# Soft attention: queries and keys of two pairs held at once, and the scores two tiles ahead made last in a step

**Trace summary.** The page is one execution under the profiler, slowest core; times in us unless marked ns, Lnnn a source line. Parts: engine busy times, 40 slices in busy tenths (PEclk is TensorE's granted clock), DMA queues, the critical chain, the costliest instruction groups (busy, mean ns, idle before and its releaser), DMA issues. The chain is left out here.

```text
span 3729.2 us, 44333 instructions
## 1 busy us (share of the span) xinstructions
PE 3041.5 (82%) x14819; PEld 2482.7 (67%) x14819; DVE 1795.1 (48%) x2174; ACT 1327.9 (36%) x1926; POOL 301.9 (8%) x279
## 2 busy tenths in 40 slices
PE   3995568998839999993999378743996699999998
PEld 3783555666738888872888366623984488888776
DVE  2897662112439999984000534485335523332334
ACT  3123551111327888873211554320102422222232
POOL 0220000000021121112221001000000000000000
PEclk8997888999759999995999687655777799999999
DMA  2115002112149999984111102001002211111122
GB/s 78 36 49 182 1 1 57 45 34 72 59 139 408 412 412 412 412 338 163 45 40 34 60 15 49 9 0 23 1 1 85 74 50 45 47 52 36 45 99 76
DMA packets 239488, 391.19 MB, mean 105 GB/s; under 512 B 38609, under 2 KB 155400, under 8 KB 239400
## 3 DMA queue, kind: packets, MB, share of 16 engines
q1 hardware_dynamic: 218184, 339.08, 25.6%
q0 software_dynamic: 9392, 29.99, 2.4%
q10 hardware_dynamic: 11824, 21.00, 1.5%
HBM read 334.33 MB, written 55.68 MB: 105 GB/s over the span
## 5 line engine op out<-in xcount | busy, mean ns | idle before, releaser
L1550 DVE TENSOR_TENSOR e_w_lo<-e_ring,e_w_hi 128x1024 fp32r<-128x1024 f32 x384 | 446.5, 1216 | 48.1 <-ACT e_w_hi L1477 48.1
L1477 ACT CAST e_w_hi<-e_ring 128x1024 fp32r<-128x1024 f32 x384 | 377.8, 1050 | 38.0 <-PE banks L1407 22.9
L1879 PE MATMUL banks<-h_hi,u_w_hi 128*128 128x512 f32 x704 | 274.7, 390 | 10.6 <-DVE u_w_lo L1913 10.6
L1880 PE MATMUL banks<-h_lo,u_w_hi 128*128 128x512 f32 x704 | 274.4, 390 | 0.0
L1881 PE MATMUL banks<-h_hi,u_w_lo 128*128 128x512 f32 x704 | 274.3, 390 | 0.0
L1405 PE MATMUL banks<-e_w_hi,e_xT_hi 128*128 128x512 f32 x512 | 203.1, 397 | 0.0
L1407 PE MATMUL banks<-e_w_hi,e_xT_lo 128*128 128x512 f32 x512 | 200.2, 391 | 0.0
L1406 PE MATMUL banks<-e_w_lo,e_xT_hi 128*128 128x512 f32 x512 | 199.8, 390 | 0.0
L485 DVE SCALAR_TENSOR_TENSOR conv<-x_first,vectors,conv 128x1024 f32<-128x1024 f32 x120 | 183.8, 1532 | 9.0
L1879 PEld LDWEIGHTS banks<-h_hi,u_w_hi 128*128 128x128 f32 x704 | 132.6, 188 | 38.4 <-issue 11.0
L1880 PEld LDWEIGHTS banks<-h_lo,u_w_hi 128*128 128x128 f32 x704 | 132.6, 188 | 27.6
(11 more groups left out here) (526 smaller groups left out, 7039.7 us busy)
## 6 DMA issues: line engine op xcount, KB each, us to landing
e_ring<-in_w_gate_e_dram SPq DMA_DIRECT2D x128, 512.0 KB, 8.3
e_ring<-in_w_up_e_dram SPq DMA_DIRECT2D x128, 512.0 KB
e_ring<-in_w_down_e_dram SPq DMA_DIRECT2D x128, 512.0 KB, 5.4
yT<-in_ffn_w_up_dram SPq DMA_DIRECT2D x44, 512.0 KB, 3.9
expert_results<-nothing SPq DMA_DIRECT2D x1, 16384.0 KB, 50.9
expert_results<-e_y ACTq DMA_DIRECT2D x32, 512.0 KB, 7.9
fd_w<-in_ffn_w_down_dram SPq DMA_DIRECT2D x44, 256.0 KB, 2.6
z_w<-in_w_in_dram SPq DMA_DIRECT2D x19, 512.0 KB, 3.9
```

The lines of the kernel that those rows point to most:

```text
L1477: nc.scalar.copy(w_hi[:, part, :], experts.ring[:, slot, :]).then_inc(w_rounded, 1)
L1550: tt(w_lo[:, part, :], experts.ring[:, slot, :], w_hi[:, part, :].bitcast(F32), ALU.subtract).then_inc(w_split, 1)
L1879: nc.tensor.matmul(bank, w_hi[:, up, k, :], h_hi[:, k, tokens], start=(k == 0), stop=False)
L1880: nc.tensor.matmul(bank, w_hi[:, up, k, :], h_lo[:, k, tokens], start=False, stop=False)
```

**Starting point.**

| what | value |
| --- | --- |
| median of three executions | 3730.36 us (3711.61 to 3744.68) |
| the profiled execution | 3730.86 us, span 3729.2 us |
| PE busy | 3041.5 us, 82% of the span |
| DVE busy | 1795.1 us, 48% |
| ACT busy | 1327.9 us, 36% |
| POOL busy | 301.9 us, 8% |
| da attention in the trace | from 374.6 us to about 560 us |
| fx attention in the trace | from about 2103 us to about 2200 us |

**Reference program.**

```python
def block(args):                       # one tile of 128 queries
    qi, bi = args
    s = jnp.einsum("bqhcd,bkhcd->bhcqk", qi, k) * scale
    s = jnp.where(mask, s, -jnp.inf)
    p = jax.nn.softmax(s, axis=-1)
    a = p[:, :, 0] - lam * p[:, :, 1]
    return jnp.einsum("bhqk,bkhe->bqhe", a, v)
...
conv_out = conformer_conv(u_conv, ...)
attn_out = diff_attention(q, k, v, lam, ...)
merged = (gates[:, :, 0] * jnp.matmul(conv_out, w_conv_out[l])
          + gates[:, :, 1] * jnp.matmul(attn_out, w_attn_out[l]))
```

**Change tried.** In da (`bufs=2`) the split queries and keys have four slots in place of two, and a pair is split as one piece of 1,024 columns: the next pair's x = 0 at the end of step 3 and x = 1 at the end of step 5 of the pair before. In fx (`bufs=1`) the room and the two pieces stay. GpSimd now rounds the queries and subtracts for the keys; ScalarE rounds the keys, VectorE subtracts for the queries. In a step TensorE makes `scores(u + 1, 1)`, turns, weighs, and makes `scores(u + 2, 0)` last; in fx, but for the last two tiles of a pair, `scores(u + 2, 0)` comes ahead of the turning. VectorE begins a step with `combine(u)`. Turned weights of x = 1 (in fx only) are copied by VectorE. To make room, `conv` is stored to device memory ahead of da and loaded again in `merge_branches`, and one exponential of each unit of da lies in a free part of `qkv`.

```diff
+        @block.sync                                   # conv_norm
+        def _(sp):
+            for c in range(CT):
+                sp.wait_ge(opened, c + 1)
+                sp.dma_start(kept[c * P:(c + 1) * P], conv[:, c, :]).then_inc(saved, 16)
...
-    pieces = ((0, 2 * P), (2 * P, S))
+    pieces = ((0, S),) if bufs == 2 else ((0, 2 * P), (2 * P, S))
...
+        @block.gpsimd
+        def _(pool):
+            def split_keys(i, piece, x):
+                cols = slice(*pieces[piece])
+                if i >= bufs and piece == 0:
+                    pool.wait_ge(scored, last_score(i - bufs, x))
+                nc.gpsimd.tensor_copy(q1[own(x), slot(i, x), cols], q_tiles[own(x), i, cols]).then_inc(q_made, 1)
+                pool.wait_ge(k_made, 2 * made(i, piece, x) - 1)
+                nc.gpsimd.tensor_tensor(k2[own(x), slot(i, x), cols], k_tiles[own(x), i, cols], k1[own(x), slot(i, x), cols].bitcast(F32),
+                                        ALU.subtract).then_inc(k_split, 1)
+
+            pool.wait_ge(filled, 1)
...
             for u, (i, t) in enumerate(units):                     # PE
-                ahead = u + 1 if u + 1 < len(units) else None
-                if t < NT - 1:
-                    scores(ahead, 0)
-                    scores(ahead, 1)
+                if u + 1 < len(units):
+                    scores(u + 1, 1)
+                if u + 2 < len(units) and bufs == 1 and t < NT - 2:
+                    scores(u + 2, 0)
                 turn_weights(u)
                 if u:
                     weigh(u - 1)
-                if t == NT - 1 and ahead:
-                    scores(ahead, 0)
-                    scores(ahead, 1)
+                if u + 2 < len(units) and (bufs == 2 or t >= NT - 2):
+                    scores(u + 2, 0)
...
             for u, (i, t) in enumerate(units):                     # ACT
-                if t < NT - 1:
-                    exps(u + 1, 0)
-                    keep_turned(u)
-                    exps(u + 1, 1)
-                    continue
-                if i + 1 < pairs:
-                    round_off(i + 1, 0)
+                if bufs == 1 and t == NT - 1 and i + 1 < pairs:
+                    for x in range(2):
+                        round_off(i + 1, 0, x)
+                if u + 1 < len(units):
+                    for x in range(2):
+                        exps(u + 1, x)
...
                 keep_turned(u)
+                if bufs == 2 and t in (3, 5) and i + 1 < pairs:
+                    round_off(i + 1, 0, t // 2 - 1)
...
             for u, (i, t) in enumerate(units):                     # DVE
-                if t < NT - 1:
-                    peaks(u + 1, 0)
-                    combine(u)
+                combine(u)
+                if u + 1 < len(units):
                     peaks(u + 1, 1)
-                    if u:
-                        finish(u - 1)
-                    continue
-                combine(u)
...
+                if u + 2 < len(units):
+                    peaks(u + 2, 0)
+                keep_turned(u)
+                if u:
+                    finish(u - 1)
...
+                if bufs == 2 and t in (3, 5) and i + 1 < pairs:
+                    split_queries(i + 1, 0, t // 2 - 1)
...
+                if c == 0:                                         # merge_branches
+                    sp.dma_start(conv[:], conv_kept.rearrange("(c p) n -> p c n", p=P)).then_inc(conv_landed, 16)
...
+                    pe.wait_ge(conv_landed, 16)
```

More of the change, by code:

```diff
@@ L488, in project_and_convolve, with conv_norm @@
     project_columns(K, "p", K.A["w_in"], h_hi, h_lo, units, slabs, vector=convolve)
-def conv_norm(K, conv):
+def conv_norm(K, conv, kept, saved):
     nc = K.nc
@@ L557, in group_norm_and_turn, with _ @@
         xn = K.sb(scope, f"{tag}_xn", [P, 2, width])
+        if saved is not None:
+            @block.sync
+            def _(sp):
+                sp.wait_ge(*saved)
         @block.scalar
@@ L675, in soft_attention @@
             for j0 in range(0, t + 1, 4):
[L676 to L679, removed]
+                counts[x] += 1
+                chunks.append((u, x, j0, min(4, t + 1 - j0), counts[x]))
+            last_chunk[u, x] = len(chunks), counts[x]
+    kept = [K.sem(f"{tag}_kept{x}") for x in range(outs)]
+    k_made, q_made, k_split, q_split, filled, scored, peaked, exped, combined, turned, weighed, finished = (K.sem(f"{tag}_{n}") for n in
+        ("k_made", "q_made", "k_split", "q_split", "filled", "scored", "peaked", "exped", "combined", "turned", "weighed", "finished"))
     decay_landed = K.sem(f"{tag}_decay_landed") if decay is not None else None
     with ExitStack() as scope, nc.Block() as block:
[L682 to L685, removed]
+        q1 = K.sb(scope, f"{tag}_q1", [P, 2 * bufs, S], F32R)
+        k1 = K.sb(scope, f"{tag}_k1", [P, 2 * bufs, S], F32R)
+        k2 = K.sb(scope, f"{tag}_k2", [P, 2 * bufs, S], F32R)
+        q2 = q1 if decay is None else K.sb(scope, f"{tag}_q2", [P, 2 * bufs, S], F32R)
         low = K.sb(scope, f"{tag}_low", [P, 2, NT])
@@ L701, in out_bank, with exps_of, slot, last_score @@
             return K.ps[:, 6 + u % 2, 0:outs * dv]
[L703 to L710, removed]
+        def exps_of(u, x):
+            return exps_room[u % 2][x][:, 0:units[u][1] + 1, :]
+        def slot(i, x):
+            return 2 * (i % bufs) + x
+        def last_score(i, x):
+            return 2 * (NT * i + NT - 1) + x + 1
+        def made(i, piece, x):
+            return 2 * NP * i + 2 * piece + x + 1
+        @block.gpsimd
[9 more added lines that the diff above has]
+            pool.wait_ge(filled, 1)
+            for i in range(pairs):
+                for piece in range(NP):
                     for x in range(2):
-                        if i:
-                            pool.wait_ge(scored, 2 * (NT * i - 1) + x + 1)
-                        pool.dma_start(k2[(1 - x) * HD:(1 - x) * HD + 2, x, :], decay[2 * i + x]).then_inc(decay_landed, 16)
+                        split_keys(i, piece, x)
+                        if decay is not None and piece == 0:
+                            pool.dma_start(k2[(1 - x) * HD:(1 - x) * HD + 2, slot(i, x), :], decay[2 * i + x]).then_inc(decay_landed, 16)
         @block.tensor
@@ L721, in scores @@
                 i, t = units[u]
-                if t in (0, 2):
-                    pe.wait_ge(lo_made, 4 * i + 2 * (t > 0) + x + 1)
+                if t == 0 or t == 2 and NP == 2:
+                    pe.wait_ge(k_made, 2 * made(i, t // 2, x))
+                    pe.wait_ge(k_split, made(i, t // 2, x))
+                    pe.wait_ge(q_split, made(i, t // 2, x))
                 if t == 0 and decay is not None:
@@ L731, in scores @@
                     keys = slice(b, min(b + HALF, n))
-                    mm(bank[:, keys], q1[:, x, queries], k1[:, x, keys], start=True, stop=False)
-                    mm(bank[:, keys], q2[:, x, queries], k2[:, x, keys], start=False, stop=(keys.stop < n))
+                    mm(bank[:, keys], q1[:, slot(i, x), queries], k1[:, slot(i, x), keys], start=True, stop=False)
+                    mm(bank[:, keys], q2[:, slot(i, x), queries], k2[:, slot(i, x), keys], start=False, stop=(keys.stop < n))
                 mm(bank[:, n - P:n], K.ident_r[:], K.causal_r[:], start=False, stop=True).then_inc(scored, 1)
             def turn_weights(u):
-                for c, (of, x, j0, count) in enumerate(chunks):
+                for c, (of, x, j0, count, _) in enumerate(chunks):
                     if of != u:
@@ L761, in weigh @@
                 last.then_inc(weighed, 1)
-            for x in range(2):
-                scores(0, x)
+            for u, x in ((0, 0), (0, 1), (1, 0)):
+                scores(u, x)
             for u, (i, t) in enumerate(units):
-                ahead = u + 1 if u + 1 < len(units) else None
-                if t < NT - 1:
-                    scores(ahead, 0)
-                    scores(ahead, 1)
+                if u + 1 < len(units):
+                    scores(u + 1, 1)
+                if u + 2 < len(units) and bufs == 1 and t < NT - 2:
+                    scores(u + 2, 0)
                 turn_weights(u)
@@ L779, in _, with round_off @@
         def _(act):
-            def round_off(i, piece):
+            def round_off(i, piece, x):
                 cols = slice(*pieces[piece])
[L782 to L789, removed]
+                if i >= bufs and piece == 0:
+                    act.wait_ge(scored, last_score(i - bufs, x))
+                nc.scalar.activation(k1[own(x), slot(i, x), cols], k_tiles[own(x), i, cols], ACT.Copy).then_inc(k_made, 1)
+                if decay is not None:
+                    nc.scalar.activation(q2[own(x), slot(i, x), cols], q_tiles[own(x), i, cols], ACT.Copy)
+                nc.scalar.activation(k1[other(x), slot(i, x), cols], k_tiles[own(x), i, cols], ACT.Copy).then_inc(k_made, 1)
             def exps(u, x):
@@ L806, in keep_turned @@
```

(104 more changed lines are left out.)

27 lines of the change are left out of this document (14 added, 13 removed).

**After the run.** Run time went up by 0.63%.

The changed kernel takes 3752.32 us (median of 20 executions, 3741.60 to 3763.86) against 3727.09 us for the kernel before (3709.58 to 3748.09): a ratio of 1.0063, 95% interval 1.0048 to 1.0077. That is 23 us slower by the ratio, and the medians are 25 us apart. The profiled execution has a span of 3751.7 us, against 3729.2 us before.

What follows compares the result with a forecast made beforehand. No engine is full in da; a loop through VectorE's and TensorE's queues sets its end. Da -7, fx -10 + 3: -14 us, plus some 4 us for TensorE's clock: -18 us, 3712 us, range 3685 to 3736 us.

Steps and rivals of the forecast that it cites:

- Pair boundaries in da: At da's three pair boundaries: with two pairs held, each becomes an ordinary step of about 4.5 us, giving back 30 us in all.
- The store and reload of conv: Storing conv ahead of da and loading it again in the merge was taken as hidden, with no time in the sum.
- The six query subtractions on the loop: In da the new pair's query subtractions stand between a maximum and the next combination: six at 1.3 us each, 8 us.
- way to end slower: GpSimd's passes slow VectorE or arrive late in da; a boundary gives back only 4 us: about 3740 us.
- TensorE's clock: Over the kernel, fewer idle stretches of TensorE raise its clock, a gain of some 4 us.
- The finishing on the loop: In da VectorE's finishing, 0.29 us, now stands between a maximum and the next combination; 32 steps make 9 us of loss.
- The start of da: At da's start GpSimd makes four passes in series, 9.5 us, replacing work ScalarE and VectorE shared: a loss of about 6 us.
- Fx: In fx, scores ahead of turning and copies moved off ScalarE gain 10 us over two pairs; GpSimd at its start loses 3.
- The forecast of 10 us: In fx TensorE is busy 34.7 of 45 us; closing half of these gaps gives 10 us over two pairs.

**Why the prediction was wrong.**

It forecast 3712 us, a gain of 18 us; the kernel lost 23 us (a ratio of 1.0063; the medians, 3752.32 against 3727.09 us, are 25 us apart). The main cause that a run shows by itself is the store of conv, which makes room for the second pair: its issues hold up the whole core for 11.5 us ahead of the first attention (da), about half of the loss. The other half stands in two places: in da the splits of the next pair and the slower steps behind them use up more than the 26.4 us that the boundaries give back, and the second attention (fx) became 10.0 us longer in its new order. Against the forecast the largest miss is inside the pairs of da, where it put 9 + 8 us for the finishing and the subtractions: the steps there cost 40 us. By the terms of the forecast:

- **Pair boundaries in da, -30 us: near.** From the combination of a pair's last tile to that of the next pair's second the kernel before took 20.7, 18.6 and 20.7 us, the changed one 11.3, 9.7 and 12.6 us: 26.4 us less. The boundaries did not become ordinary steps of 4.5 us but took 7.1, 5.5 and 8.0 us; the step behind each gave the rest.
- **The store and reload of conv "taken as hidden", 0 us: this step failed; it was put at nothing without a reason.** The reload is hidden. The store's transfers are, too. Its issues are not: the first stood on SyncE for 10.90 us while a 16 MB clearing issued 34 us before was under way, the four took 14.76 us, the block's end waits for every engine, and ScalarE stood for 11.5 us longer. That the clearing is what holds the first issue was not tried by itself. Put into the old kernel alone, store and reload cost 11 us (1.0028, 1.0010 to 1.0046); with the store issued in the next block instead the changed kernel lost 0.31% in place of 0.63%.
- **The six query subtractions on the loop, 8 us: this step failed in its size.** The six steps that hold one grew by 20.7 us, 3.3 to 3.6 us each. The subtraction, priced at 1.3 us, took 3.0 to 3.2 us five times, because it ran beside GpSimd's subtraction, and 1.36 us the sixth time, when it began 0.3 us before GpSimd's end. With the two engines made to wait for each other it took 1.22 us, but then GpSimd's key subtraction fell on VectorE's combination, which took 2.34 us in place of 0.95 us, and da became only 5.9 us shorter. The prediction had named GpSimd's slowing of VectorE as its way to end slower, but looked for the loss at the boundaries. The Trainium skill says in "SBUF — State Buffer", section "Who interferes with whom", that a VectorE instruction with two SBUF inputs contends with a GpSimd instruction that reads SBUF, and that the one that comes second waits for the whole of the other. The trace agrees: VectorE's subtraction, 0.20 us behind GpSimd's, ended 1.08 us after it; GpSimd's rounding, which came next, took 1.92 us where it takes 1.03 us alone. A maximum, which reads the banks, was not slowed: with the engines made to wait, one of 1,024 columns lay wholly inside a GpSimd subtraction of 2.38 us and took 1.23 us, against 1.22 us before the change.
- **TensorE's clock, -4 us: wrong sign.** In place of one long wait of TensorE at a boundary, of 6.8 us, there are two of 5.3 us in each of the first two pairs and waits of 5.3 and 3.6 us in the third. In the first pair the granted clock of the steps behind them was 0.68 and 0.60, where the kernel before ran them at 1.00. These steps, with no split in them, were 1.2 to 2.6 us longer in the three pairs, 12.8 us together.
- **The finishing on the loop, +9 us: its way is shown, its size only in part.** Eight steps that hold neither a split nor a slower clock are 0.2 us longer each, and with the finishing moved ahead of the second maxima seven of them are as long as before; 0.2 us in all 32 would make 6 us. With the finishing so moved da was 5.7 us shorter, but 5.3 us of that lie in the last pair, whose last steps also run at a lower clock in one trace and not in another.
- **The start of da, +6 us: too large.** From the first instruction to the first combination it was 11.9 us and became 14.3 us, 2.4 us more.
- **Fx, -7 us net: this step failed, it became +10 us.** Its start cost 1.6 us. The later quiet steps did get shorter, by 0.2 to 0.5 us each, 2.1 us in all. The forecast of 10 us had taken half of all the time in which TensorE was not busy in a window of 45 us; of these 10.3 us, 6.1 us lay in the start and the boundary and 4.2 us in the steady steps. And the last step of the first pair and the boundary grew by 7.1 and 2.1 us (the step behind fell by 1.8 us), the last step of the second pair by 2.0 us. What the trace shows there, and no run tried apart: ScalarE copies turned weights only behind both exponentials, TensorE stood 2.37 us in place of 1.32 us in the last step of the first pair, its clock fell to 0.65 in that window and 0.50 in the next (1.00 and 0.79 before), and six passes of rounding (2179.94 to 2184.80 us) stand on ScalarE between the first exponential of the new pair and the copies that the old pair's last weighing needs. With the second attention alone run by the helper of the kernel before this part took 109.8 us again, against 119.0 and 109.0 us.

So the measured loss is 10.8 us ahead of da, 14.4 in da and 10.0 in fx in the profiled execution; 12.7 us of it were given back in the other stretches, 8.4 us of this in the attention behind fx, which the change leaves alone and which took 190 to 199 us over the traces, also where fx was the old one. With all four taken out at once (the store issued a block later, the finishing moved, GpSimd and VectorE kept apart, fx in the old order) the kernel took 0.9982 of the time before (0.9962 to 1.0002), and with the store alone moved 1.0031. So the other three count for about 18 us together, but each by itself left the time where it was (1.0061 to 1.0071), and how the 18 us divide among them is not shown. What is left of da's loss lies in the last steps of the pairs, where the splits stand (28.8 us there against 25.9 us given back at the boundaries); that GpSimd's subtraction beside the combination is what makes them long was read from the trace, not tried.

**What to carry to other kernels.**

A transfer that is hidden is not yet an issue that is hidden: look what its queue holds at that moment, and who waits for the issuing engine at the end of the block. Before work is handed to GpSimd, look which passes of VectorE with two SBUF operands run at that moment on the path; moving one of them away here only handed the wait to the next. Where a loop runs through TensorE as here, price a new wait in it twice: the wait, and the slower steps behind it (20.7 and 12.8 us in da). Before the gaps of a window are counted as gain, take out those of its start and its end (6.1 of 10.3 us in fx).

**What the runs showed of the hardware.**

- A DMA issue on SyncE's queue lasted 7.10 to 11.04 us while a 16 MB transfer issued 34 to 38 us before was under way, where later ones of the same size took 0.85 to 1.25 us.
- Where a VectorE pass over two tiles in SBUF began behind a GpSimd subtraction of 2.34 us, it took about as much longer as the other still had to run: a subtraction of 1.22 us became 2.95 to 3.35 us, and a combination of 640 columns took 2.34 to 2.53 us in place of 0.89. A maximum from the banks, wholly inside such a subtraction, kept its 1.23 us.
- After TensorE had stood 5.3 us in da, five turns took 1.33 us in place of 0.77 us (the same step before the change, at a granted clock of 1.00), and PE was busy 5.12 us in that step where it was for 3.54 us.
